# Latents turned two units ahead through two PSUM banks, head turns regrouped, and the meta values accumulated in PSUM, in a hybrid SSD and latent-attention decoder step

## The diff under test

- The z product goes to banks 5 and 6, and ScalarE copies it to SBUF in the second block (`z_taken`) instead of at the end of the first.
- Even units turn their latents in bank 0 and odd units in bank 7, and TensorE turns unit n + 2 behind the product of unit n, where it turned unit n + 1 ahead of it. The low part follows two units ahead as well.
- The second query unit comes one place earlier. Where two head turns fall to one step, one of them still goes ahead of the product. The decay sums (bank 7) move from step 6 to step 7, with the turn of unit 9 behind them, and the first scan turn goes ahead of one head turn.
- In the third block the y norm goes from heads 6 and 7 to heads 3 and 4, its transposes and the spread of the meta values go to head 6 (banks 7 and 1), and the transpose of the meta probabilities to head 7 (bank 0). The meta values are accumulated onto the heads' values in bank 6, right behind the last head, and one multiply takes the sum out of PSUM; before, it was a copy, an add and a multiply, and the meta product stood between the parts of the first half of the output product.

```diff
@@ -394,10 +395,6 @@
             act.activation(g.lr[:, NT:], g.lss[:, NT:], ACT.Ln, bias=c["eps"]).then_inc(S["lr_ln"], 1)
             act.wait_ge(S["lr_ln"], 2)
             act.activation(g.lr[:, NT:], g.lr[:, NT:], ACT.Exp, scale=-0.5).then_inc(S["lr_done"], 1)
-            for i, (t, zb, qb) in enumerate(z_tiles):
-                R = rows(t)
-                act.wait_ge(S["z_ready"], 1)
-                act.activation(g.z[i][0:R, :], ps[0:R, zb, :], ACT.Copy, scale=rstd[0:R, t:t + 1])
 
         @block.vector
...
@@ -562,9 +559,9 @@
                 for m in range(4):
                     n = at_unit[kind, m]
                     pe.wait_ge(S["lo_done"], n + 1)
+                    if kind == "z" and m == 0:
+                        pe.wait_ge(S["xbc_taken"], CT - 1)
                     for t, zb, qb in z_tiles:
-                        if kind == "q" and m == 0 and t == 0:
-                            pe.wait_ge(S["xbc_taken"], CT - 1)
                         for i in range(2):
                             k = 2 * m + i
...
@@ -636,7 +633,7 @@
     og = part(heads_a, 3 * SW + 2 * GW, KL)
     ysc, zc = sb("ysc", [P, 4]), sb("zc", [P, 4])
 
-    units = [("k", 0), ("q", 0), ("k", 1), ("k", 2), ("k", 3), ("k", 4), ("q", 1)] + [("k", t) for t in range(5, NT)]
+    units = [("k", 0), ("q", 0), ("k", 1), ("k", 2), ("k", 3), ("q", 1)] + [("k", t) for t in range(4, NT)]
     NU = len(units)
     q_tile = (0, LAST)
 
...
@@ -657,6 +654,12 @@
         dst = g.kT[0:QK, 4 * b:4 * b + 4, keys_of(i)] if kind == "k" else (qT0, g.qT)[i][0:QK, 4 * b:4 * b + 4, 0:r]
         return kind, dst, ps[0:QK, 5 + b, 0:4 * r].rearrange("p (h r) -> p h r", r=r)
 
+    def in_turned(n):
+
+        kind, i = units[n]
+        w = (KV if kind == "k" else KQ) * rows(tile_of(n))
+        return ps[:, 7 * (n % 2), 0:w]
+
     def tile_of(n):
         kind, i = units[n]
         return i if kind == "k" else q_tile[i]
...
@@ -666,7 +669,8 @@
     AT_OG, AT_TOT, AT_OL, AT_OC, AT_SS, AT_GM = P, 384, 392, 408, 440, 444
     SCAN_X, SCAN_B, SCAN_SUM, SCAN_LAST = (0, 3), 4, 7, 2
     K_LAST = NU - 1
-    SCAN_TURN = 4
+    SCAN_TURN = 3
+    QT_STEP, SUM_STEP = K_LAST - 1, 7
     att = Attention(S, g, ps, {})
 
     def cache_turned(t):
...
@@ -757,19 +761,27 @@
                 if n >= 2:
                     act.wait_ge(S["up_ready"], n - 1)
                 if kind == "k":
-                    act.activation(latT_hi[n % 2][:, :, 0:R], ps[:, 0, 0:KV * R].rearrange("p (k r) -> p k r", r=R), ACT.Copy).then_inc(S["in_hi_done"], 1)
+                    act.activation(latT_hi[n % 2][:, :, 0:R], in_turned(n).rearrange("p (k r) -> p k r", r=R), ACT.Copy).then_inc(S["in_hi_done"], 1)
                 else:
                     for j in range(KQ):
...
+                act.activation(bn[t % 2][0:R, :], ps[0:R, SCAN_B, 0:P], ACT.Copy).then_inc(S["bn_done"], 1)
+
             turned(0)
+            turned(1)
+            for i, t in enumerate((LAST, 0)):
+                R = rows(t)
+                ins = act.activation(g.z[i][0:R, :], ps[0:R, Z_BANKS[i], :], ACT.Copy, scale=g.rstd[0:R, t:t + 1])
+            ins.then_inc(S["z_taken"], 1)
             for n, (kind, i) in enumerate(units):
-                if n + 1 < NU:
-                    turned(n + 1)
                 for m in early:
                     if turns[m][0] == n:
                         take_turned(m)
-                (keys if kind == "k" else queries)(n, i)
-                if n == K_LAST:
-                    act.wait_ge(S["qtl_ready"], 1)
-                    act.activation(qt_hi, ps[:, 7, 0:KV * H].rearrange("p (k h) -> p k h", k=KV), ACT.Copy).then_inc(S["qtl_hi_done"], 1)
-                    act.activation(qrr[:, :], ps[:, 7, KV * H:(KV + 1) * H], ACT.Copy).then_inc(S["qrr_done"], 1)
-                if n >= 2 and units[n - 2][0] == "q":
-                    query_norm(units[n - 2][1])
+                if kind == "k":
+                    key_squares(n, i)
+                if n == SUM_STEP:
+                    key_rstd(i)
+                    act.wait_ge(S["sums_ready"], 1)
+                    act.activation(sums[:, :], ps[:, 7, 0:13 * SH], ACT.Copy)
+                    act.activation(esums[:, :], ps[:, 7, 0:13 * SH], ACT.Exp).then_inc(S["sums_done"], 1)
+                    values(n, i)
+                    turned(n + 2)
+                elif n == K_LAST:
+                    qt_high()
+                    key_rstd(i)
+                    scan_b(0)
+                elif kind == "k":
+                    if n + 2 < NU:
+                        turned(n + 2)
+                    key_rstd(i)
+                    values(n, i)
+                else:
...
-                    act.activation(sums[:, :], ps[:, 7, 0:13 * SH], ACT.Copy)
-                    act.activation(esums[:, :], ps[:, 7, 0:13 * SH], ACT.Exp).then_inc(S["sums_done"], 1)
-            def scan_b(t):
-                R = chunk(t)
-                act.wait_ge(S["bT_ready"], t + 1)
...
@@ -1001,26 +1029,28 @@
                                   in1=bc(wj[0:R, t, :], SP_, 2), op=ALU.mult).then_inc(S["xw_done"], 1)
 
             low_part(0)
+            low_part(1)
             for n in range(NU):
                 kind, i = units[n]
-                low_part(n + 1)
                 if kind == "k":
                     key_sums_of(i)
+                low_part(n + 2)
+                if n == K_LAST:
+                    scan_tile(0)
                 if n == K_LAST:
                     dve.wait_ge(S["qrr_done"], 1)
                     dve.wait_ge(S["qtl_hi_done"], 1)
                     dve.tensor_tensor(out=qt_lo, in0=ps[:, 7, 0:KV * H].rearrange("p (k h) -> p k h", k=KV), in1=qt_hi.bitcast(F32),
                                       op=ALU.subtract).then_inc(S["qtl_done"], 1)
-                    scan_tile(0)
+                if kind == "k":
+                    normed_keys(n, i)
+                if 2 <= n and units[n - 2][0] == "q":
...
@@ -1253,11 +1284,13 @@
             def turn_in(n):
                 kind, i = units[n]
                 R = rows(tile_of(n))
-                if n >= 1:
-                    wait_in(n - 1)
+                if n >= 2:
+                    wait_in(n - 2)
+                if n == SUM_STEP + 2:
+                    pe.wait_ge(S["sums_done"], 1)
                 for j in range(KV if kind == "k" else KQ):
                     src = g.ckv[0:R, i, j * P:(j + 1) * P] if kind == "k" else g.cq[0:R, (1 - i) * QL + j * P:(1 - i) * QL + (j + 1) * P]
-                    ins = pe.transpose(ps[:, 0, j * R:(j + 1) * R], src, ident[0:R, 0:R])
+                    ins = pe.transpose(in_turned(n)[:, j * R:(j + 1) * R], src, ident[0:R, 0:R])
                 ins.then_inc(S["in_ready"], 1)
 
             def up(n):
...
@@ -1328,14 +1363,15 @@
                 pe.matmul(ps[:, b, :], bn[t % 2][0:R, :], xw[t % 2][0:R, :], start=(t in (0, LAST)), stop=(t >= LAST - 1)).then_inc(S["state_step"], 1)
 
             turn_in(0)
+            turn_in(1)
             for n in range(NU):
-                if n + 1 < NU:
-                    turn_in(n + 1)
                 for m in early:
                     if turns[m][0] == n:
...
@@ -1347,28 +1383,32 @@
                     for m, (l, x) in enumerate(((c["lower"], own), (c["upper"], own), (c["ones"], own), (c["sel16"], dt[:, DT, 0, :]), (c["sel16"], dts[:, :]))):
                         ins = pe.matmul(ps[:, 7, w + m * SH:w + (m + 1) * SH], l, x, start=True, stop=True)
                     ins.then_inc(S["sums_ready"], 1)
-                if n >= K_LAST - 1:
+                if n in (QT_STEP, QT_STEP + 1):
 
                     pe.wait_ge(S["hT_done"], turn_of("q", 0))
                     pe.wait_ge(S["hT_act"], turn_of("q", 0))
                     pe.wait_ge(S["sums_done"], 1)
                     pe.wait_ge(S["wkT"], 16)
-                    i = n - K_LAST + 1
+                    i = n - QT_STEP
                     for h in range(H):
                         pe.matmul(ps[:, 7, i * H + h:i * H + h + 1], wkT[:, h, i * P:(i + 1) * P], qT0[0:NOPE, h, SROW:SROW + 1], start=True, stop=True)
+                if n == QT_STEP + 1:
+                    pe.matmul(ps[:, 7, KV * H:(KV + 1) * H], c["rep"][NOPE:QK, :], qT0[NOPE:QK, :, SROW], start=True, stop=True).then_inc(S["qtl_ready"], 1)
                 if n == K_LAST:
-                    pe.matmul(ps[:, 7, KV * H:(KV + 1) * H], c["rep"][NOPE:QK, :], qT0[NOPE:QK, :, SROW], start=True, stop=True).then_inc(S["qtl_ready"], 1)
+                    pe.wait_ge(S["k_done"], NT - 1)
+                    pe.wait_ge(S["v_done"], NT - 1)
+                    scan_turn(0)
                 for m, (step, _, _) in enumerate(turns):
                     if step == n and m not in early:
                         turn_heads(m)
-
-            pe.wait_ge(S["k_done"], NT - 1)
-            pe.wait_ge(S["v_done"], NT - 1)
-            scan_turn(0)
-            turn_heads(NU - 2)
+                if n == SUM_STEP:
+                    turn_in(n + 2)
+
```

(115 more changed lines are left out.)

15 lines of the change are left out of this document (6 added, 9 removed).

## The computation

```python
z, xbc, dt_raw, c_q, c_kv, kr_raw = project(hp, attn_norm_g[l], w_in[l])
ssd_p, h_p, conv_p = ssd_branch(z, xpad, dt_raw, h0, ((N_META, N_META), (t - N_META, SSD_CHUNK)), *ssd_w)
lat_p = rmsnorm(c_kv, kv_norm_g[l])
kr_p = apply_rope(kr_raw, cos_p[None], sin_p[None])
q = mla_queries(c_q, q_norm_g[l], w_uq[l], cos_p[None, :, None], sin_p[None, :, None], gq)
k, v = mla_keys_values(lat_p, kr_p, w_ukv[l], gk)
att_p = block_causal_attention(q, k, v)
hp = finish_layer(hp, ssd_p, att_p, *ffn_w)

def mla_keys_values(lat, kr, w_ukv, gk):
    kv = (lat @ w_ukv).reshape(b, t, MLA_HEADS, QK_NOPE + V_DIM)
    k = jnp.concatenate([kv[..., :QK_NOPE], kr_h], axis=-1)
    return rmsnorm(k, gk), kv[..., QK_NOPE:]

def finish_layer(x, ssd_out, att, mla_out_g, w_out, ffn_norm_g, w_gate, w_up, w_down):
    mla_out = rmsnorm(att.reshape(b, t, MLA_WIDTH), mla_out_g)
    h = x + jnp.concatenate([ssd_out, mla_out], axis=-1) @ w_out
    n = rmsnorm(h, ffn_norm_g)
    return h + (jax.nn.silu(n @ w_gate) * (n @ w_up)) @ w_down
```

## The kernel as it stood

| | before |
|---|---|
| device time, median of 3 runs (lowest, highest) | 487.75 us (487.18, 489.27) |
| the profiled execution: its own time | 488.62 us |
| its span on the slowest core (core 5) | 486.8 us |
| spans of all 8 cores | 476.0 to 486.8 us |
| mean granted TensorE clock of core 5, of core 7 | 0.951, 0.974 |
| TensorE, VectorE, ScalarE busy on core 5 | 93%, 48%, 34% |

### Its profile

How to read it: one execution, slowest core, us unless ns; L and a number is a source line. 1 busy time by engine, 2 the same in 40 slices (tenths; PEclk the granted TensorE clock), 3 DMA queues, 4 the chain that set the end, 5 groups by cost and what they waited for, 6 DMA issues and landing times. The chain is left out here.

```text
span 486.8 us, 7855 instructions; the slowest of 8 cores (476.0 to 486.8 us)
## 1 busy us (share of the span) xinstructions
PE 454.3 (93%) x3210; PEld 407.5 (84%) x3210; DVE 232.7 (48%) x503; ACT 167.3 (34%) x347; POOL 17.4 (4%) x38
## 2 busy tenths in 40 slices
PE   1999999999889999899999989698899999999996
PEld 1998999997536777578999966577789999999996
DVE  2962467786836463549777684424325111111111
ACT  5925442244536453266455534114102000000000
POOL 0000300000051200000000000000000000000000
PEclk9999999997989996799999999759979999999999
DMA  7971111143279610000000000299999799771001
GB/s 210 313 202 72 32 35 34 32 127 133 98 163 166 96 28 11 1 0 2 1 1 23 1 2 1 86 323 330 333 343 345 240 279 324 295 271 77 1 1 43
DMA packets 14444, 61.78 MB, mean 127 GB/s; under 512 B 5621, under 2 KB 6791, under 8 KB 10759
## 3 DMA queue, kind: packets, MB, share of 16 engines
q1 hardware_dynamic: 13688, 56.56, 36.0%
q0 software_dynamic: 720, 4.72, 4.9%
HBM read 60.30 MB, written 0.98 MB: 126 GB/s over the span
## 5 line engine op out<-in xcount | busy, mean ns | idle before, releaser
L1865 PE MATMUL ps<-f_nT,f_wgu 128*128 128x129 f32 x704 | 80.4, 274 | 0.0
L1865 PEld LDWEIGHTS ps<-f_nT,f_wgu 128*128 128x128 f32 x704 | 79.5, 191 | 0.0
L511 PE MATMUL ps<-p_x_hi,p_w_hi 128*128 128x348 f32 (+3 forms) x136 | 43.6, 321 | 0.1
L511 PE MATMUL ps<-p_x_hi,p_w_lo 128*128 128x348 f32 (+3 forms) x136 | 43.6, 321 | 0.0
L511 PE MATMUL ps<-p_x_lo,p_w_hi 128*128 128x348 f32 (+3 forms) x136 | 43.5, 320 | 0.0
L1876 PE MATMUL ps<-a_pr,f_wdn 128*128 128x129 f32 x352 | 40.9, 275 | 0.0
L1876 PEld LDWEIGHTS ps<-a_pr,f_wdn 128*128 128x128 f32 x352 | 40.1, 191 | 0.0
L1737 ACT ACTIVATE a_pr<-a_pr 128x258 f32<-128x258 f32 x11 | 4.6, 417 | 97.9 <-DVE a_pr L1796 97.9
L1796 DVE TENSOR_TENSOR a_pr<-ps,f_rb 128x258 f32<-128x258 f32 x11 | 4.7, 427 | 58.3 <-PE ps L1865 58.3
L516 PE MATMUL ps<-p_w_hi,p_x_hi 128*128 128x296 f32 x64 | 19.2, 320 | 10.6 <-DVE p_w_lo L412 10.6
L850 ACT ACTIVATE k_ksq<-ps 128x512 f32<-128x512 f32 x33 | 19.6, 595 | 23.5 <-PE ps L1408 23.5
(11 more groups left out here) (406 smaller groups left out, 947.2 us busy)
## 6 DMA issues: line engine op xcount, KB each, us to landing
f_wgu<-w_gu SPq DMA_DIRECT2D x11, 2048.0 KB, 13.3
f_wdn<-w_dn SPq DMA_DIRECT2D x11, 1024.0 KB, 6.6
e_raw<-xT SPq DMA_DIRECT2D x8, 521.0 KB, 5.8
f_wout<-w_out SPq DMA_DIRECT2D x1, 4096.0 KB, 15.9
e_heads_a<-w_units SPq DMA_DIRECT2D x6, 512.0 KB, 4.1
p_raw_w<-w_units SPq DMA_DIRECT2D x3, 512.0 KB, 6.0
p_raw_q<-w_units SPq DMA_DIRECT2D x3, 512.0 KB, 6.8
e_heads_a<-w_uq SPq DMA_DIRECT2D x1, 1152.0 KB, 5.5
```

What stands on the lines that cost most here:

```text
L511: ins = pe.matmul(dst, *((ws, xs) if turned else (xs, ws)), start=first and m == 0, stop=last and m == 2)
L1865: ins = pe.matmul(ps[:, ff_bank(i, half), b * TK:(b + 1) * TK], wgu[i % RING][:, k, cols], nT[:, k, :], start=(k == 0), stop=(k == KD - 1))
```

## Measured

The kernel now needs 1.5% less time.

The changed kernel takes 481.32 us (median of 10 runs) against 488.81 us for the kernel before (10 runs beside it). The ratio of the times is 0.985, with a 95% interval of 0.982 to 0.989: 1.5% faster, about 7 us.

What follows compares the result with a forecast made beforehand. The prediction took TensorE, busy for 93% of the span, to bound the kernel. Its savings, 1.2 + 1.5 + 2 + 3 + 1.7 + 1 + 2 = 12.4 us, gave 475.4 us, range 469 to 482.

Steps and rivals of the forecast that it cites:

- 1.7 for the order: Third block: meta product first and the norm under the 64 matmuls, 10.2 us where 11.9 were, 1.7 us saved.
- 1 for the moved transposes: Third block: turns of y and spread of the meta values, about 1.5 us, go into a wait of head 6; 1 us saved.
- 2 for the clock: Output product's second half: its 64 matmuls took 10.35 us against 7.7 at full clock; less idle time ahead returns 2 us.
- 1.2 for the barrier: Between projection and key stage: TensorE starts 2.3 us late; moving ScalarE's copies of z behind the barrier saves 1.2 us.
- 1.5 for low parts of latents: Key stage: TensorE waits 2.4 us in all for low parts of latents; about 1.5 us of it should go.
- 2 for the head turns: Key stage: waits of 1.3 and 1.2 us between head turns through banks 5 and 6; about 2 us should go.
- 3 for the clock: Key stage: granted clock 0.64 over 18 us costs some 6.5 us; without the last two gaps, 3 us saved.
- The rival: Key stage: decay sums ahead of a turn into bank 7 and longer ScalarE lists open new gaps; 491 us, slower 0.03.
- The second stretch of 18 us: In the slower case, new gaps pull the clock down for another such stretch while the old one stays: 491 us.

## Looking back

### Why the prediction was right about the direction and the third block, and wrong about the key stage

**The main cause.** The kernel became about 7 us faster since the third block, from its first head turn to the first gate product, got shorter: from 45.1 to about 40.7 us on most cores, and from 51.4 us on the slowest. On a second chip the change's third block alone, on the key stage of before, ran in 499.2 us against 503.7 us; the change's key stage alone in 503.8 us against the same 503.7 us. The greater part of the block's gain is one move: the product of the meta tokens' values comes early and is accumulated onto the heads' values (which also spares a copy and an add), so that 40 or more matmuls of the output product run while VectorE and ScalarE sum, square, take the root and scale. That move alone took the stage's mean from 44.8 to 42.1 us there, and the whole block's change took it to 41.5 us. The size of the gain depends on the chip: on a third one, where a clock of 0.81 held most cores through the feed-forward stage, the whole change ran in 504.5 us against 505.9 us, though its cores with the full clock gained 6.0 us.

**Luck in the total.** The prediction forecast 475.4 us, 12.4 us less than before, with a range of 469 to 482 us, and 481.3 us lies in it. Of the 12.4, it gave 7.7 us to the projection's end and the key stage, which lost 0.3 us, and 4.7 us to the third block, which gave 4.4 us on the usual core. That the time still came into the range is luck: on the cores that set it, the third block lost about 6 us more before the change, which the sum did not have.

**The third block's sum.** The prediction counted 4.7 us there: 1.7 for the order, 1 for the moved transposes, 2 for the clock. Four cores at 45.1 us before show 4.4 us in the mean, so the sum holds, but its terms offset each other. On core 0 the order gave 2.7 us: from the start of the output product (or the meta product ahead of it) to its second half it took 11.9 us before and 9.3 us after. The prediction had 10.2, with 7.7 us for 64 matmuls that took 7.15. The moved transposes gave 0.3 us up to that point, and the clock 1.6: the second half of the output product took 7.41 us where it took 9.05 (and 10.35 on core 5, 2.9 us more).

The clock's share came with a wait of 2.2 us on TensorE that is gone. In the traces with the old block and the late meta product, the granted clock fell to 0.50 behind that wait on 8 of 16 cores (6 of 8 on the first chip, 2 of 8 on the second); in the six traces with the early product it fell there on none of 48 cores. The Trainium skill, page "TensorE: Matmul & The Clock Gate", section "What's actually happening", says that an idle matrix engine falls to 1.2 GHz and has to be busy again to get 2.4; the trace agrees where the clock fell, with 0.50 from 354 to 358 us on core 3 before, and 1.00 throughout this stretch after.

**What the sum did not have: the two slowest cores.** Before, two of the eight cores took 51.3 and 51.4 us for the third block and set the time; the prediction read core 5, one of them, and did not compare it with the others. On such a core the granted clock is 0.50 from the barrier on for 14 us, on the others for about 4, although TensorE does the same work there. No third block of over 43.3 us shows in any trace with the change's third block or with the early meta product. The change leaves TensorE's order in heads 3 to 5 as it was, and no long stretch shows in the one trace of the old block on another chip either, so no run shows that the change is what ended it. On the slowest core about 5 of the 10.8 us hang on that (10.2 us more at 0.50) and are open; another 1.3 come from the second half of the output product (10.35 us against 9.05), where the clock stayed at 0.50 for 6.8 us and not 3.4. It was no single case: on the third chip 6 of the 22 spans of full-clock cores of the kernel before were 485 to 488 us, and none of the change's 14 was above 477.9.

**The key stage, where the step failed.** The prediction counted 7.7 us: 1.2 for the barrier, 1.5 for low parts of latents, 2 for the head turns, 3 for the clock. Measured: 0.6 us in the mean for the barrier, and 0.9 us lost in the stage (78.1 to 79.0 us). The plan's own part came true (waits for low parts from 2.4 to 0.3 us, the two waits for head turns of 1.2 and 1.3 us gone), but the prediction followed TensorE's list and not ScalarE's. In the change ScalarE takes the turned heads out of PSUM only after the key norm's root, for which it waits on VectorE, and after the copy of the values; at the two steps with two head turns, TensorE stands before a full bank for 3.0 and 2.4 us. With ScalarE's copy of the turned heads put ahead of these two at just those steps, the waits became 1.2 us each, the key stage went from 78.5 to 72.6 us in the mean, and the kernel from 504.5 to 497.5 us on one chip. On another, the kernel with this order ran in 491.9 us and the one with the third block's change alone in 499.2 us: so this half of the change, with the order it lacks, gave 7.3 us there, close to the 7.7 that the prediction had counted.

**The clock in the key stage.** The prediction hoped to keep 3 us. Over all cores the full-speed time that the stage lost to its granted clock went from 7.0 to 6.2 us, so 0.8 came of it, while TensorE's idle time rose from 5.1 to 6.5 us. A clock of 0.70 over 20 us on one core turned into 0.88 and 0.89 over 40 us on the same core, 20 x 0.30 = 6.0 us of full-speed time lost against 20 x 0.12 + 20 x 0.11 = 4.6, and new waits of 3.0 and 2.4 us stand where the old ones are gone. With the waits at 1.2 us the loss was 2.5 us in the mean, against 5.7 us in the change on the same chip.

**The barrier.** The copies of z left it, and the gap fell from 2.3 to 1.3 or 1.4 us on six cores, close to the 1.2 us counted. On two it rose to 2.9 us: on core 0, one of them, VectorE's last scaling of the query latents ends at 134.1 us, 2 us after TensorE's last projection, and holds the barrier in the place of ScalarE.

**The rival.** The prediction's way to a slower kernel was a wait for the decay sums that pulls the clock down. It is in the trace of the change on all eight cores: a wait of 0.6 us, and within 1.5 us of the wait's start the beginning of a stretch of 3.4 us at 0.50, worth 1.7 us of full-speed time. The kernel before shows no lowered clock between 142 and 182 us on any core. The second stretch of 18 us and the 491 us did not come. No run removes this wait alone, so that it causes the fall is not shown.

**One flag.** The early product needs all eight heads and the meta values in one accumulation: only the first matmul of the first head starts it. The Trainium skill, page "PSUM — Partial Sum Buffer", section "PSUM: the matmul accumulator", says that a starting matmul clears the written bits of its whole bank, which is why the other heads must not carry the flag. No run here had them carry it, so no trace shows what that would do.

### What to carry to other kernels

When a change reorders one engine's list, follow the list of every engine that empties its buffers: a copy that stands behind a wait for a third engine turns into the producer's wait, and the deeper prefetch of the latents did not help against it here. Put the copy that frees a PSUM bank ahead of work that waits. In the tail of a block, do early the small product that a long chain of norms hangs on, and lay the independent matmuls behind it. A wait saved there can count twice, as time and as clock: here the clock had fallen behind it on 8 of 16 cores. Before summing, look at the same stage on all cores: the core that sets the time may have a loss that the others lack.

### What the runs showed of the hardware

The granted clock behind one and the same barrier differs between cores of one execution: 0.50 for about 4 us on six cores and for 14 us on two, with the same instructions on TensorE. And on the chips of the experiments a third level shows in the feed-forward stage, on cores in pairs (0 and 1, 2 and 3, and so on): a granted clock of 0.81, with 4.27 us for 32 matmuls that take 3.57 us at full clock.

```profile
370.00:390.00 20.00, 20.00 (x152) 20.00 (x151) 1.71 (x4) 0.42 (x1) 0.00 (x0) 0.81 1.00 351
390.00:410.00 20.00, 20.00 (x152) 20.00 (x151) 3.42 (x8) 0.84 (x2) 0.00 (x0) 0.81 0.79 290
```

These are two stretches on core 7 of the kernel in which ScalarE takes the turned heads first. The columns are the stretch, its length, busy time and instructions of PE, PEld, DVE, ACT and POOL, the granted clock, the DMA share and GB/s. The Trainium skill, page "TensorE: Matmul & The Clock Gate", section "Seeing it yourself", tells of a current limiter that takes a whole die to 13/16 of 2.4 GHz, which is 0.81. The number agrees, but the extent does not: in one trace of the change cores 4 and 5 stood at 0.81 and cores 6 and 7 of the same die at 1.00. In the two traces of the first chip all eight cores did the same matmuls at 1.00.
